# Prompt attention with the values of two heads on the two halves of TensorE's columns

## The chip, the cores and the metric

The kernel runs on one core of one Trainium2 chip. The metric is device time in microseconds (us) of one execution; 3 runs of the kernel before gave 3344.64 us in the median (3341.32 to 3348.79). Engines are named as in the profile: PE is TensorE's matmuls, PEld its weight loads, DVE is VectorE, ACT ScalarE, POOL GpSimd and SP SyncE.

## The reference

The program is one step of a decoder of two layers over a prompt of 1024 tokens and 8 sample requests. Only the attention of the prompt is touched. Layer 0 has 8 query heads of 64 dimensions in 2 key/value groups and three branches whose results are weighted by gates; layer 1 has 16 heads, a window of 128 and a learned sink for each head. All is fp32.

```python
# layer 0, per query block (nsa_attend)
s_c = einsum('bqgrd,bngd->bgrqn', q, kc) * scale           # 63 compressed keys
p_c = masked_softmax(s_c, c_end[None, :] <= q_pos[:, None])
s_s = einsum('bqgrd,bgqkjd->bgqrkj', q, k_sel) * scale + bias   # selected blocks, causal
s_w = einsum('bqgrd,bwgd->bgrqw', q, kw) * scale + wbias        # window of 512
return gates[..., 0:1] * o_c + gates[..., 1:2] * o_s + gates[..., 2:3] * o_w
# layer 1 (swa_attend): window of 128, with a sink
m = maximum(max(s, axis=-1), sink)
e = exp(s - m)
p = e / (sum(e, axis=-1) + exp(sink - m))
return einsum('bgrnqk,bnkgd->bnqgrd', p, v)
```

With 1024 tokens there are 16 blocks of 64 and 16 are selected, so for the prompt the selected branch is causal attention over all keys.

## The kernel before

`stage_attend` (line 1115) is called twice: from `layer_a` (line 2943) for layer 0, here the NSA call, and from `layer_c_mix` (line 1516) for layer 1, the SWA call. Everything around it, the projections, the other mixers and the feed-forward layers, stays as it is.

The work is a list of tasks. A task is one tile of 128 queries, one head and one branch; there are 8 query tiles, so 192 tasks in the NSA call (compressed, selected, window for each head) and 128 in the SWA call. A task of the selected branch in tile i has i + 1 key tiles of 128 keys, one of the window branch at most 5, one of the compressed branch 63 keys in one tile, one of the SWA call 2 (1 in tile 0). Scores are made negated, so that the softmax's maximum is a minimum.

Each engine runs its own program over the steps t, in an order written out by hand, with semaphores between the engines:

- PE at step t makes the scores of task t (two fp32r matmuls for each 512 keys, a high and a low part of the keys, line 1307), then transposes the probabilities of task t - 2 (line 1325, at most four key tiles into one PSUM bank, two banks in turn), then multiplies the transposed probabilities of task t - 3 with the values (line 1345). There the probabilities are the stationary operand (128 keys by 128 queries), and 65 columns move: 64 values and a column of ones, which gives the sum of the softmax. The scores wait until the exponential of task t - 2 has read its two banks (line 1298).
- VectorE adds the bias to the scores in PSUM and takes the minimum, for the keys nearest to the diagonal with a table (256 keys, line 1385), for those far from it by a reduction (selected, line 1384) or with a mask (window from tile 4 on, line 1382).
- ScalarE takes the exponential out of PSUM into one of three buffers in SBUF (line 1441). It also rounds the queries of the next tile for fp32r (`split_queries`, called at the step where t mod the tasks of a tile is 4).
- `copy_groups` (line 1205) copies the transposed probabilities out of their banks, the even groups on ScalarE, the odd ones on VectorE, ahead of the exponential of that step on ScalarE and behind the minimum of that step on VectorE.
- A unit is 2 heads with their 3 branches (6 tasks) in the NSA call, 4 heads (4 tasks) in the SWA call. After its last values VectorE takes the sums, inverts them, multiplies with the gates and scales the heads (lines 1401 to 1416). In the NSA call GpSimd adds the three branches (lines 1282 and 1287). The heads then lie with the queries on the partitions, and at the end of a tile PE turns them, 128 features at a time (line 1325 too, from `obuf`), for the output projection.

At the start GpSimd lays the values out beside their columns of ones (lines 1256 to 1266), while bias tables are loaded by DMA.

Of the kernel before, what the change touches and what calls it, by code (L numbers as in the profile page):

```python
# [18 lines left out]
ALU = mybir.AluOpType  # L19
ACT = mybir.ActivationFunctionType  # L20
AX = mybir.AxisListType.X

P = 128
# [1091 lines left out]
def stage_attend(k, qT, n_heads, branches, oT, gates, space, probs_space, prefetch=None):  # L1115


    nc = k.nc
    nb = len(branches)
    per_group = n_heads // G  # L1120
    tasks = [(i, h, b) for i in range(TT) for h in range(n_heads) for b in range(nb)]
# [7 lines left out]
    feat = n_heads // 2  # L1129
    VW = HD + 1  # L1130
    widest = 2 * P if swa else TT * P
# [11 lines left out]
    n_steps = n + 6  # L1143
    groups, of_step, of_task, of_tile = [], [], {}, {}
    for t in range(n_steps):
        mine = []
        if 0 <= t - 2 < n:
            m = len(key_tiles(t - 2))
            for g0 in range(0, m, 4):
                of_task[t - 2] = len(groups)  # L1150
                mine.append(len(groups))
                groups.append((t - 2, None, g0, min(4, m - g0)))
        if t >= 6 and (t - 5) % per_tile == 0:
            i = (t - 5) // per_tile - 1
            for f0 in range(0, feat, 4):
                of_tile[i] = len(groups)
                mine.append(len(groups))
                groups.append((None, i, f0, 4))
        of_step.append(mine)

    with ExitStack() as st:
        btab, pt = space(n_heads, 2 * P), space(2, TT, P)
        pbuf, obuf = probs_space(3, widest), probs_space(2, n_heads * HD)
        vbuf = probs_space(TT, nb - 1 if not swa else 1, G, VW)
        vcmp = k.sb(st, "v_cmp", [P, G, VW])
# [5 lines left out]
        tmp = k.sb(st, "scaled", [P, 2, per_unit, HD])  # L1171
        half = k.sb(st, "half_sum", [P, 2, unit_heads, HD])
# [11 lines left out]
        s_qh, s_q, s_sin, s_ev, s_half, s_o, s_v, s_v0, s_p0 = (k.sem(x) for x in (  # L1184
            "q_high", "q_split", "sink_in_ready", "heads_scaled", "half_summed", "heads_out", "values_laid",
            "values_zeroed", "probs_zeroed"))
# [13 lines left out]
        def unit_out(unit):  # L1200
            i, u = divmod(unit, units_tile)
            c0 = u * unit_heads * HD
            return obuf[:, i % 2, c0:c0 + unit_heads * HD].rearrange("p (h d) -> p h d", d=HD)

        def copy_groups(eng, par, t):
            copy = eng.tensor_copy if par else eng.copy
            for gi in of_step[t]:
                if gi % 2 != par:
                    continue
                task, i, a, m = groups[gi]  # L1210
                bank = k.ps[:, 4 + gi % 2, 0:m * P]
                eng.wait_ge(s_tr, gi + 1)
                if task is None:
                    copy(oT[:, a:a + 4, i * P:(i + 1) * P], bank.rearrange("p (f q) -> p f q", q=P)).then_inc(s_pt[par], 1)
                else:
                    if task >= 2:
                        eng.wait_ge(s_pv, task - 1)
                    copy(pt[:, task % 2, a:a + m, :].rearrange("p a b -> p (a b)"), bank).then_inc(s_pt[par], 1)  # L1218

        with nc.Block() as block:  # L1220
# [10 lines left out]
            def _(pool):  # L1231
                pool.memset(farmask[:, :], 0.0).then_inc(s_mask0, 1)
                pool.memset(cmask[:, :, :], 0.0).then_inc(s_mask0, 1)
                pool.memset(vcmp[:, :, :], 0.0).then_inc(s_v0, 1)
                pool.memset(vbuf[:, :, :, :, HD:VW], 1.0).then_inc(s_v, 1)
# [18 lines left out]
                pool.wait_ge(s_v0, 1)  # L1254
                laid = 1
                for b, br in enumerate(branches):
                    if br["kind"] == "cmp":
                        pool.memset(vcmp[0:NCK, :, HD:VW], 1.0).then_inc(s_v, 1)
                        dst, src = vcmp[0:NCK, :, 0:HD], br["v"].rearrange("p (g d) -> p g d", d=HD)
                        pool.tensor_copy(dst, src).then_inc(s_v, 1)  # L1260
# [1809 lines left out]
```

## Time and profile before

| | |
|---|---|
| median of 3 runs | 3344.64 us |
| the profiled execution | 3344.84 us, span 3342.6 us |
| PE busy in the span | 2978.1 us (89%) |
| PEld | 2845.0 us (85%) |
| DVE | 1503.2 us (45%) |
| ACT | 958.3 us (29%) |
| POOL | 803.8 us (24%) |
| mean granted clock of PE | 0.918 |

A busy time is the sum of an engine's instructions; matmuls overlap in the pipeline, so two that last 0.27 us each can start 0.11 us apart. The granted clock is 1.00 at 2.4 GHz and 0.50 at 1.2 GHz. An fp32 matmul (not fp32r, not a transpose) appears as two instructions, each with a weight load.

### The profile page before, as it was taken

What the parts mean: (1) busy time and instruction counts of PE and PEld (TensorE: products, weight loads), DVE (VectorE), ACT (ScalarE), POOL (GpSimd) and SP (SyncE); (2) the same over time, 40 slices, a digit from 0 to 9 for tenths busy, and PEclk for the clock granted to TensorE, in tenths of its full rate; (3) what the DMA queues carried; (4) which work ended last, traced back from release to release, by engine and by line L of the source; (5) the groups of instructions that cost most, each with busy time, mean ns of one, the idle gap of its engine ahead of it and who ended that gap; (6) DMA issues with size and microseconds to landing.
All of it is one profiled execution on the core that took longest, in us unless ns stands there. A gap on an engine that the chain in (4) does not pass through costs nothing. (4 is left out here: it accounts for less than half of the span.)

```text
span 3342.6 us, 51241 instructions
## 1 busy us (share of the span) xinstructions
PE 2978.1 (89%) x19604; PEld 2845.0 (85%) x19604; DVE 1503.2 (45%) x3264; ACT 958.3 (29%) x1699; POOL 803.8 (24%) x612
## 2 busy tenths in 40 slices
PE   6997886646999889999999999937879999999999
PEld 5997886346899489999999999917869999999998
DVE  3417763724777433441442443176643441341441
ACT  4213444304555132210211122135633211120111
POOL 1123442502210222222222223152113222222221
PEclk8998998755999889999999999957979999999999
DMA  8224442032000611111111111000011111111112
GB/s 185 54 74 118 149 148 71 0 96 76 1 1 1 252 54 39 47 47 44 50 40 48 44 51 44 27 30 11 1 53 40 47 42 49 50 42 51 40 47 75
DMA packets 270086, 195.90 MB, mean 59 GB/s; under 512 B 56372, under 2 KB 260254, under 8 KB 263375
## 3 DMA queue, kind: packets, MB, share of 16 engines
q1 hardware_dynamic: 262827, 143.17, 15.5%
q0 software_dynamic: 6912, 50.33, 4.3%
q8 instruction: 106, 1.74, 0.2%
q14 instruction: 57, 0.47, 0.1%
q10 hardware_dynamic: 184, 0.20, 0.0%
HBM read 173.49 MB, written 24.39 MB: 59 GB/s over the span
## 5 line engine op out<-in xcount | busy, mean ns | idle before, releaser
L578 PE MATMUL ps<-xf_hi,w_hi 128*128 128x344 f32 x2352 | 756.6, 322 | 9.9 <-POOL w_lo L569 9.9
L580 PE MATMUL ps<-xf_hi,w_lo 128*128 128x344 f32 x2352 | 753.1, 320 | 0.0
L579 PE MATMUL ps<-xf_lo,w_hi 128*128 128x344 f32 x2352 | 752.4, 320 | 0.0
L569 POOL TENSOR_TENSOR w_lo<-w_raw,w_hi 128x1024 fp32r<-128x1024 f32 (+1 forms) x162 | 384.8, 2376 | 1473.7 <-ACT w_hi L565 1473.7
L578 PEld LDWEIGHTS ps<-xf_hi,w_hi 128*128 128x128 f32 x2352 | 443.6, 189 | 11.3 <-issue 11.2
L579 PEld LDWEIGHTS ps<-xf_lo,w_hi 128*128 128x128 f32 x2352 | 443.3, 188 | 0.7 <-issue 0.7
L580 PEld LDWEIGHTS ps<-xf_hi,w_lo 128*128 128x128 f32 x2352 | 443.5, 189 | 0.0
L578 PE MATMUL ps<-hid_hi,w_hi 128*128 128x344 f32 x1056 | 339.4, 321 | 0.0
L580 PE MATMUL ps<-hid_hi,w_lo 128*128 128x344 f32 x1056 | 337.6, 320 | 0.0
L579 PE MATMUL ps<-hid_lo,w_hi 128*128 128x344 f32 x1056 | 336.9, 319 | 0.0
L565 ACT CAST w_hi<-w_raw 128x1024 fp32r<-128x1024 f32 (+1 forms) x162 | 165.6, 1022 | 386.9 <-PE ps L580 384.0
L923 DVE TENSOR_TENSOR hbuf<-ps,rstd 128x344 f32<-128x344 f32 x132 | 67.7, 515 | 353.6 <-PE ps L580 353.6
L822 ACT ACTIVATE conv<-conv 128x1032 f32<-128x1032 f32 x44 | 47.0, 1067 | 606.8 <-DVE conv L935 606.8
L578 PEld LDWEIGHTS ps<-hid_hi,w_hi 128*128 128x128 f32 x1056 | 198.6, 188 | 0.5
L580 PEld LDWEIGHTS ps<-hid_hi,w_lo 128*128 128x128 f32 x1056 | 198.5, 188 | 0.0
L579 PEld LDWEIGHTS ps<-hid_lo,w_hi 128*128 128x128 f32 x1056 | 198.2, 188 | 0.0
L981 DVE TENSOR_TENSOR hT<-hT,ps 128x344 f32 x96 | 49.3, 513 | 285.8 <-PE ps L580 285.8
L2009 PE MATMUL ps<-chunksT,w1s 128*128 128x128 f32 x1024 | 143.8, 286 | 14.4 <-ACT chunksT L2137 13.6
L2009 PEld LDWEIGHTS ps<-chunksT,w1s 128*128 128x128 f32 x1024 | 131.8, 201 | 17.8 <-issue 8.9
L944 DVE TENSOR_TENSOR hid_lo<-conv,hid_hi 128x344 f32 (+1 forms) x132 | 99.9, 757 | 97.0 <-ACT hid_hi L826 97.0
L1942 POOL COPY grouped<-chunks 128x512 f32<-128x512 f32 x128 | 97.5, 769 | 181.4 <-PE ps L2000 165.6
L1345 PE MATMUL ps<-kvT,s_space 128*128 128x65 f32 x1056 | 136.7, 274 | 0.9 <-DVE s_space L1218 0.6
(542 smaller groups left out, 5537.7 us busy)
## 6 DMA issues: line engine op xcount, KB each, us to landing
w_raw<-in_ffn_w_up_dram SPq DMA_DIRECT2D x44, 512.0 KB, 3.8
w_raw<-in_ffn_w_gate_dram SPq DMA_DIRECT2D x44, 512.0 KB
w_raw<-in_ffn_w_down_dram SPq DMA_DIRECT2D x32, 448.0 KB, 3.6
w_raw<-in_ffn_w_down_dram SPq DMA_DIRECT2D x16, 512.0 KB, 3.8
w_raw<-in_a_w_in_dram SPq DMA_DIRECT2D x14, 512.0 KB, 3.9
w_raw<-in_c_w_in_dram SPq DMA_DIRECT2D x10, 512.0 KB, 3.9
residual<-hT SPq DMA_DIRECT2D x1, 4128.0 KB, 13.2
hT<-residual SPq DMA_DIRECT2D x1, 4128.0 KB, 13.7
```

What stands on the lines that cost most here:

```text
L565: act.copy(self.parts.hi[:, slot, 0:kt, :], self.raw[:, slot, 0:kt, :]).then_inc(self.s_hi, 1)
L569: pool.tensor_tensor(self.parts.lo[:, slot, 0:kt, :], self.raw[:, slot, 0:kt, :], self.parts.hi[:, slot, 0:kt, :].bitcast(F32), ALU.subtra ...
L578: pe.matmul(psum, w_hi, x_hi, start=(a == 0), stop=False)
L579: pe.matmul(psum, w_hi, x_lo, start=False, stop=False)
L580: ins = pe.matmul(psum, w_lo, x_hi, start=False, stop=(a == kt - 1))
L822: act.activation(z[:, :], z[:, :], ACT.Gelu_apprx_tanh).then_inc(s_gelu, 1)
L923: dve.tensor_tensor(hb[:, 2 + c * CH:2 + (c + 1) * CH], k.ps[:, c, 0:CH], r[:, chunk(c)], ALU.mult).then_inc(s_free, 1)
L944: dve.tensor_tensor(hid.lo[:, bass.ds(it, 1), chunk(c)], z[:, chunk(c)].unsqueeze(1), hid.hi[:, bass.ds(it, 1), chunk(c)].bitcast(F32), AL ...
L981: dve.tensor_tensor(h, h, k.ps[:, 3 * s + c:3 * s + c + 1, 0:CH], ALU.add).then_inc(s_free, 1)
L1345: ins = pe.matmul(out, pt[:, v % 2, x, :], value, start=(x == 0), stop=(x == len(kts) - 1))
L1942: pool.tensor_copy(R[:, x, :].rearrange("p (s d) -> p s d", d=HD), src[:, x // 2, x % 2]).then_inc(s_r, 1)
L2009: ins = pe.matmul(sums(x)[:, h * P:(h + 1) * P], w1s[:, x // 2, 4 * half + a, :], xT[:, n % NXT, a, :], start=(half == 0 and a == 0), stop ...
```

## The change

The tasks of a tile are reordered: two heads of the same group go in turn through each branch, so tasks 2j and 2j + 1 share their keys and values. The values become the stationary operand (keys by 64 columns) and the transposed probabilities move (128 queries). The output of the even head goes to PSUM partitions 0 to 63, that of the odd head to 64 to 127: the heads come out with their features on the partitions, two heads below each other, as the output projection wants them. They are made at every odd step for tasks t - 5 and t - 4, and the transposes for task t - 3.

The sum of the softmax now comes from the exponential (`accum_out`). VectorE writes the biased scores to one of four buffers in SBUF, and the exponential works in place there, so scores wait for the minimum of task t - 2 and no longer for its exponential. Far keys of the selected branch go through the same add-and-minimum with a column of zeros. Since the queries now lie along the free dimension, the factors have to be spread over partitions: for each unit a group of matmuls (factors repeated over 64 columns, times the identity) writes them into a bank of the transposes, a copy takes them to `spread`, and VectorE multiplies the heads with it. The turning of the heads at the end of a tile and the laid-out values go.

```diff
-    tasks = [(i, h, b) for i in range(TT) for h in range(n_heads) for b in range(nb)]
+    tasks = [(i, 2 * pair + odd, b) for i in range(TT) for pair in range(n_heads // 2) for b in range(nb)
+             for odd in range(2)]
...
-    n_steps = n + 6
+    n_steps = n + 7
...
-        if 0 <= t - 2 < n:
+        if 0 <= t - 3 < n:
...
-        if t >= 6 and (t - 5) % per_tile == 0:
-            i = (t - 5) // per_tile - 1
-            for f0 in range(0, feat, 4):
-                of_tile[i] = len(groups)
-                mine.append(len(groups))
-                groups.append((None, i, f0, 4))
+        unit = (t - 4) // per_unit - 1
+        if (t - 4) % per_unit == 0 and 0 <= unit < n_units:
+            mine.append(len(groups))
+            groups.append((None, unit, 0, blocks))
...
+        btab, pt = space(n_heads, 2 * P), probs_space(4, most, P)
+        pbuf = [space(most * P), space(most * P), probs_space(most * P), k.sb(st, "probs", [P, most * P])]
+        spread = probs_space(2, blocks, P)
+        sums = k.sb(st, "row_sums", [P, 3, per_unit])
...
         def heads_out(unit):
-            return k.ps[:, 6 + unit % 2, 0:per_unit * VW].rearrange("p (a c) -> p a c", c=VW)
+            return k.ps[:, 6 + unit % 2, 0:blocks * P].rearrange("p (a q) -> p a q", q=P)
+        def factors(unit, slot):
+            return fac[:, unit % 2, slot:slot + 1].to_broadcast([P, HD])
...
# PE
                         if t >= 2:
-                            pe.wait_ge(s_exp, t - 1)
+                            pe.wait_ge(s_max, t - 1)
...
+                        if task is None:
+                            pe.wait_ge(s_fac, unit + 1)
+                            for x in range(m):
+                                for odd in range(2):
+                                    ins = pe.matmul(bank[odd * HD:(odd + 1) * HD, x * P:(x + 1) * P], factors(unit, 2 * x + odd),
+                                                    k.ident[:, :], start=True, stop=True)
+                            ins.then_inc(s_tr, 1)
+                            continue
...
-                    if 0 <= t - 3 < n:
+                    if 0 <= t - 4 < n and t % 2 == 1:
+                        first = t - 5
...
-                        out = heads_out(unit)[:, slot, :]
+                        keys = NCK if width(first) == NCK else P
                         for x, kti in enumerate(kts):
-                            value = vcmp[:, g, :] if width(v) == NCK else vbuf[:, kti, max(0, b - 1), g, :]
-                            ins = pe.matmul(out, pt[:, v % 2, x, :], value, start=(x == 0), stop=(x == len(kts) - 1))
+                            for odd in range(2):
+                                out = heads_out(unit)[odd * HD:(odd + 1) * HD, slot // 2, :]
+                                ins = pe.matmul(out, value(branches[b], kti, g), pt[0:keys, (first + odd) % 4, x, :],
+                                                start=(x == 0), stop=(x == len(kts) - 1))
...
# VectorE
+                        dst = pbuf[t % 4]
                         dve.wait_ge(s_sc, t + 1)
+                        if t >= 4:
+                            dve.wait_ge(s_tr, of_task[t - 4] + 1)
...
+                                far = bc(farmask[:, P:P + 1], [[0, w - near]])
                                 if kind == "win" and i >= 4:
-                                    link(biased_min(sc[:, 0:w - near], farmask[:, 0:w - near], -4 * NEG, first))
-                                else:
-                                    link(dve.tensor_reduce(first, sc[:, 0:w - near], AX, ALU.min))
+                                    far = farmask[:, 0:w - near]
+                                link(biased_min(dst[:, 0:w - near], sc[:, 0:w - near], far, -4 * NEG, first))
...
-                    if t >= 4 and (t - 3) % per_unit == 0 and (t - 3) // per_unit <= n_units:
+                    unit = (t - 2) // per_unit - 1
+                    if (t - 2) % per_unit == 0 and 0 <= unit < n_units:
...
+                            link(dve.tensor_scalar(tot[:, par, :], sums[:, unit % 3, :], 1e-30, None, ALU.max))
...
+                    unit = (t - 5) // per_unit - 1
+                    if (t - 5) % per_unit == 0 and 0 <= unit < n_units:
...
+                        dve.tensor_tensor(out, heads_out(unit), spread[:, unit % 2, :, :], ALU.mult).then_inc(s_ev, 1)
...
# ScalarE
-                        if t >= 3:
-                            act.wait_ge(s_tr, of_task[t - 3] + 1)
-                        act.activation(pbuf[:, t % 3, 0:width(t)], scores(t), ACT.Exp, scale=-1.0,
-                                       bias=negm[:, unit % 3, slot:slot + 1]).then_inc(s_exp, 1)
+                        act.activation(pbuf[t % 4][:, 0:width(t)], pbuf[t % 4][:, 0:width(t)], ACT.Exp, scale=-1.0,
+                                       bias=negm[:, unit % 3, slot:slot + 1],
+                                       accum_out=sums[:, unit % 3, slot:slot + 1]).then_inc(s_exp, 1)
```

## Rows read from the trace of the kernel before

**Rows 1.** Busy by window, NSA tiles 0, 4: PE, PEld, DVE, ACT, POOL, clock, DMA.
```profile
788.40:820.20 31.80, 28.38 (x137) 27.68 (x138) 15.50 (x84) 16.19 (x47) 7.86 (x15) 0.50 0.37 138
...
909.90:953.70 43.80, 43.80 (x355) 41.63 (x354) 31.56 (x108) 25.14 (x50) 6.18 (x10) 1.00 0.00 1
```
**Rows 2.** Busy time by window: one query tile of the SWA call.
```profile
2377.00:2399.60 22.60, 19.78 (x138) 18.56 (x138) 14.53 (x58) 14.17 (x33) 4.71 (x2) 0.85 0.01 1
```
**Rows 3.** Instruction groups by shape, NSA call: busy us, mean ns, idle before.
```profile
L1345 PE MATMUL ps<-kvT,s_space 128*128 128x65 f32 x1056 | 136.7, 274 | 0.9 <-DVE s_space L1218 0.6 <-ACT s_space L1218 0.4
...
L1325 PE MATMUL ps<-ident,kvT 128*128 128x128 f32 x624 | 109.8, 288 | 2.8 <-POOL kvT L1287 2.6 <-DVE s_space L1218 0.2
...
L1345 PE MATMUL ps<-v_cmp,s_space 128*128 128x65 f32 x128 | 23.4, 267 | 0.0
```
**Rows 4.** Instruction groups by shape, SWA call.
```profile
L1345 PE MATMUL ps<-probs_space,attend_space 128*128 128x65 f32 x480 | 79.6, 291 | 5.4 <-ACT attend_space L1218 2.0 <-DVE attend_space L1218 1.9
...
L1325 PE MATMUL ps<-ident,probs_space 128*128 128x128 f32 x304 | 63.4, 303 | 15.4 <-ACT attend_space L1218 14.1 <-DVE probs_space L1408 1.0 <-DVE attend_space L1218 0.3
```
**Rows 5.** Timeline of PE's weight loads, tile 7: start us, length us, what, count.
```profile
1078.76 0.86 PEld L1325 LDWEIGHTS ps<-ident,kvT 128*128 128x128 f32 x8
...
1081.29 1.87 PEld L1345 LDWEIGHTS ps<-kvT,s_space 128*128 128x128 f32 x16
```
**Rows 6.** Timeline of PE in the sample stage, four transposes and two products.
```profile
1107.18 0.66 PE L2726 MATMUL ps<-ident,win_rows 128*128 128x128 f32 x4
1107.77 1.07 PE L2730 MATMUL ps<-win_kT,qb 128*64 128x512 f32 x2
1108.77 0.66 PE L2726 MATMUL ps<-ident,win_rows 128*128 128x128 f32 x4
```
**Rows 7.** Timeline of PE, sample stage, eight transposes and four products.
```profile
1153.42 1.09 PE L2765 MATMUL ps<-ident,sel_rows 128*128 128x128 f32 x8 [1.47 <-DMA sel_rows<-in_cache_nsa_sel_dram,sel_index]
1154.44 1.93 PE L2753 MATMUL ps<-sel_kT,qb 128*64 128x512 f32 x4
1156.30 1.09 PE L2765 MATMUL ps<-ident,sel_rows 128*128 128x128 f32 x8
```
**Rows 8.** Timeline of PE at line 2061, outputs on two partition halves.
```profile
353.20 0.65 PE L2061 MATMUL ps<-hids,w2c 64*64 64x256 f32 x4
```
**Rows 9.** Timeline of ACT at line 205, an activation that also sums.
```profile
14.88 0.18 ACT L205 ACTIVATION_READ_ACCUMULATOR hT<-xt 128x1 f32 x1
15.10 1.06 ACT L205 ACTIVATE hT<-xt 128x1024 f32<-128x1024 f32 x1
```
**Rows 10.** Instruction groups of DVE by shape, NSA call.
```profile
L1363 DVE CUSTOM_DVE_ANT_0 ps<-ps,s_space,negmax_far 128x256 f32<-128x256 f32 x96 | 47.3, 493 | 3.4
L1218 DVE COPY s_space<-ps 128x512 f32<-128x512 f32 x43 | 29.6, 689 | 7.1 <-PE ps L1325 7.1
...
L1363 DVE CUSTOM_DVE_ANT_0 ps<-ps,farmask 128x384 f32<-128x384 f32 x32 | 18.1, 566 | 23.7 <-PE ps L1307 23.3
```
**Rows 11.** Timeline of ACT at the start of an SWA tile.
```profile
2399.26 1.03 ACT L1426 CAST q_split<-cqT 64x1024 fp32r<-64x1024 f32 x1
...
2402.45 0.37 ACT L1218 COPY attend_space<-ps 128x256 f32<-128x256 f32 x1
```
**Rows 12.** Timeline of PE's weight loads, same place.
```profile
2402.87 1.02 PEld L1325 LDWEIGHTS ps<-ident,probs_space 128*128 128x128 f32 x8 [2.59 <-ACT attend_space L1218]
```
**Rows 13.** Timeline of PE's weight loads, steady units of the SWA call.
```profile
2412.65 0.52 PEld L1345 LDWEIGHTS ps<-probs_space,attend_space 128*128 128x128 f32 x4 [0.30 <-DVE attend_space L1218]
...
2414.36 0.19 PEld L1307 LDWEIGHTS ps<-ck_hi,q_split 128*128 128x128 f32 x1 [0.28 <-ACT probs_space L1441]
...
2416.95 0.52 PEld L1345 LDWEIGHTS ps<-probs_space,attend_space 128*128 128x128 f32 x4 [0.30 <-DVE attend_space L1218]
```
**Rows 14.** Timeline of POOL, two units of tile 7.
```profile
1062.37 0.46 POOL L1282 TENSOR_TENSOR half_sum<-scaled 128x128 f32<-128x128 f32 x1 [12.81 <-DVE scaled L1415]
...
1075.29 0.46 POOL L1282 TENSOR_TENSOR half_sum<-scaled 128x128 f32<-128x128 f32 x1 [11.86 <-DVE scaled L1415]
```

More of the change, by code:

```diff
@@ L1209, in copy_groups @@
                     continue
-                task, i, a, m = groups[gi]
+                task, unit, a, m = groups[gi]
                 bank = k.ps[:, 4 + gi % 2, 0:m * P]
@@ L1213, in copy_groups @@
                 if task is None:
-                    copy(oT[:, a:a + 4, i * P:(i + 1) * P], bank.rearrange("p (f q) -> p f q", q=P)).then_inc(s_pt[par], 1)
-                else:
-                    if task >= 2:
-                        eng.wait_ge(s_pv, task - 1)
-                    copy(pt[:, task % 2, a:a + m, :].rearrange("p a b -> p (a b)"), bank).then_inc(s_pt[par], 1)
+                    if unit >= 2:
+                        eng.wait_ge(s_ev, unit - 1)
+                    copy(spread[:, unit % 2, :, :].rearrange("p a q -> p (a q)"), bank).then_inc(s_pt[par], 1)
+                else:
+                    if task >= 4:
+                        eng.wait_ge(s_pv, task // 2 - 1)
+                    copy(pt[:, task % 4, a:a + m, :].rearrange("p a b -> p (a b)"), bank).then_inc(s_pt[par], 1)
         with nc.Block() as block:
@@ L1253, in _ @@
                 pool.wait_ge(s_q, 2)
[L1254 to L1260, printed above, removed]
-                        laid += 2
-                    else:
-                        for g in range(G):
-                            dst, src = vbuf[:, :, max(0, b - 1), g, 0:HD], br["v"][:, :, g * HD:(g + 1) * HD]
-                            pool.tensor_copy(dst, src).then_inc(s_v, 1)
-                        laid += G
-                pool.wait_ge(s_v, laid)
                 for i in range(TT):
@@ L1310, in _ @@
                     for gi in of_step[t]:
-                        task, i, a, m = groups[gi]
+                        task, unit, a, m = groups[gi]
                         if gi >= 2:
@@ L1350, in _ @@
                 link = Chain(dve, s_dve)
-                dve.memset(pbuf[:, :, 0:P], 0.0).then_inc(s_p0, 1)
+                for x in range(4):
+                    dve.memset(pbuf[x][:, 0:P], 0.0).then_inc(s_p0, 1)
                 dve.wait_ge(s_mask, 2)
@@ L1360, in _, with biased_min @@
                     dve.wait_ge(s_sink, 1)
-                def biased_min(sc, table, first, out):
-                    return dve.tensor_tensor_reduce(out=sc, in0=sc, in1=table, scale=1.0, scalar=first, op0=ALU.add,
+                def biased_min(dst, sc, table, first, out):
+                    return dve.tensor_tensor_reduce(out=dst, in0=sc, in1=table, scale=1.0, scalar=first, op0=ALU.add,
                                                     op1=ALU.min, accum_out=out)
@@ L1399, in _ @@
                         if swa:
                             dve.wait_ge(s_esink, unit + 1)
-                            link(dve.tensor_tensor(tot[:, par, :], got[:, :, HD], esink[:, par, :], ALU.add))
+                            link(dve.tensor_tensor(tot[:, par, :], sums[:, unit % 3, :], esink[:, par, :], ALU.add))
                         else:
-                            link(dve.tensor_scalar(tot[:, par, :], got[:, :, HD], 1e-30, None, ALU.max))
-                        link(dve.reciprocal(rec[:, par, :], tot[:, par, :]))
+                            link(dve.tensor_scalar(tot[:, par, :], sums[:, unit % 3, :], 1e-30, None, ALU.max))
@@ new lines, in _ @@
+                    unit = (t - 5) // per_unit - 1
+                    if (t - 5) % per_unit == 0 and 0 <= unit < n_units:
+                        i, u = divmod(unit, units_tile)
+                        dve.wait_ge(s_pv, (unit + 1) * blocks)
+                        group = next(gi for gi, x in enumerate(groups) if x[1] == unit)
+                        dve.wait_ge(s_pt[group % 2], group // 2 + 1)
+                        if swa:
+                            out = oT[:, u * blocks:(u + 1) * blocks, i * P:(i + 1) * P]
+                        else:
```

109 lines of the change are left out of this document (48 added, 61 removed).

## The prediction

> **What bounds the kernel now.** I read the page first: PE is busy 89% of the span and the chain that ended last runs through PE, most of it in the large matmuls of the linear stages, which the change leaves alone. So only the two calls of `stage_attend` can move the time: the NSA call (tiles 0 to 7 from about 788 to 1100 us) and the SWA call (about 2267 to 2440 us). Next I read the busy time by query tile. In tile 4 of the NSA call PE is busy for all of 43.8 us and DVE for 31.56 us; tile 0 runs at a granted clock of 0.50 [rows 1]. So the NSA call is bound by PE from the middle tiles on, with DVE at 72% behind it. The SWA call is different: a tile of 22.6 us has 19.8 us of PE at a mean clock of 0.85 [rows 2]; the missing time lies at the start of each tile, where ScalarE rounds the next queries from 2399.26 to 2402.45 and only then copies transposed probabilities, while PE sits idle for 2.59 us [rows 11, 12]. In the steady units of four tasks, 4.30 us apart, PE still waits 0.28 and 0.30 us [rows 13].
>
> **What a value matmul costs before.** An fp32 matmul is two instructions in the trace. The NSA call has 1056 + 128 of them, so 592 key tiles times heads, and 624 transposes, of which 32 turn the summed heads; the SWA call has 480, so 240, and 304 transposes, of which 64 turn the heads [rows 3, 4]. Sixteen weight loads of values take 1.87 us; less the 0.19 us of the last, 15 steps, that is 0.112 us each or **0.224 us a key tile and head**; the same for transposes gives (0.86 - 0.14) / 7 = 0.103 to 0.109 us; I take 0.109 [rows 5].
>
> **What a value matmul costs after.** Now the values are the stationary operand, 64 columns wide, and 128 queries stream. The price of streaming and of going between full-width and half-width work stands in the sample stage, where four transposes and two 64-column fp32 matmuls of 512 columns repeat every 1108.77 - 1107.18 = 1.59 us, and eight and four of them take 1156.30 - 1153.42 = 2.88 us [rows 6, 7]. If the work is w and the two changes of width cost s, w + s = 1.59 and 2w + s = 2.88: w = 1.29, **s = 0.30 us** for in and out. From w, 512 columns take (1.29 - 4 x 0.109) / 2 = 0.43 us, so 128 columns 0.107 to 0.109 us and a whole fp32 matmul 0.218 us. Do the halves of two heads run side by side? Line 2061 writes to partitions 0 to 63 and 64 to 127 in turn: four instructions of 256 columns end within 0.65 us [rows 8]. At 0.43 us for 512 columns four in a row would stream for 4 x 0.215 = 0.86 us, before the last one's way through the array. So they overlap, and I take **0.218 us a key tile for both heads**, with 0.436 us as the other bound (no overlap).
>
> The Trainium skill, TensorEngine Tiling (Array Packing), section Tiling Modes, says that changing the tiling mode drains TensorE, without a price. It speaks against this change, and rows 6 and 7 agree: 0.30 us a round trip. Were the switch free, the sums below would be 224 x 0.30 = 67 us lower.
>
> **PE's work, part by part.** NSA call: removed 592 x 0.224 = 132.6 us and 32 x 0.109 = 3.5 us. Added: 296 x 0.218 = 64.5 us of paired values; a switch for each of 96 pairs of tasks, 28.8 us; and for each of 32 units a group that spreads the factors (six half-width matmuls with the identity, 3 x 0.218) with its own switch, 32 x 0.954 = 30.5 us. Net 123.8 - 136.1 = **-12 us**. Per unit, with N key tiles over the three branches, it is 1.75 - 0.23 N: +1.1 us in tile 0 (N = 3), even at N = 7 to 8, -0.8 us in tile 4 (N = 11), -1.4 us in tile 7 (N = 14).
> SWA call: removed 240 x 0.224 + 64 x 0.109 = 60.7 us; added 120 x 0.218 + 64 x 0.30 + 32 x (0.436 + 0.30) = 69.0 us. Net **+8 us**.
>
> **The other engines.** ScalarE's exponential now also sums: a read of the accumulator follows it. In line 205 the next instruction starts 15.10 - 14.88 = 0.22 us after that read starts [rows 9], so up to 0.2 us for each of 192 + 128 tasks; ScalarE has room for it (25 of 44 us in a tile) [rows 1]. VectorE's far part of a selected row changes from a reduce to the add-and-minimum form and its read, at about the same price (0.566 us for 384 columns) plus some 0.1 us. Scores written to SBUF instead of PSUM: no row shows that form; bounds -0.1 to +0.1 us a task, I take 0. The factor chain is the same three small operations, the product has the same size, and the spread's copy (0.4 to 0.55 us a unit, an estimate from the 0.69 us for 512 columns) takes the place of the copy of turned heads. GpSimd's laying out of values goes; it ran while the first scores waited for bias tables, so nothing is gained. No DMA is added or moved. VectorE gets a wait for the transposes of four tasks back before it overwrites their buffer; PE issues those one step before the scores that VectorE waits for anyway, so it never comes last, and nothing queued behind it is later. ScalarE loses its wait for the transposes of three tasks back.
>
> **What is late next.** Values now run on odd steps alone; an even step holds only scores and transposes. The transposes have two PSUM banks, and the copies out of them go to ScalarE and VectorE in turn, each behind that engine's work on the newest scores. Tile 4, step with the first selected scores: PE then has left, before it needs the window copies, 5 transposes (0.55 us), the next scores and one transpose. One head of tile 4 takes 43.8 / 8 = 5.5 us; less 11 x (0.224 + 0.109), 1.8 us are for three scores, so 0.7 us at most for the large ones. That is 1.3 us of cover. VectorE needs 0.2 us to see the scores end (an estimate: four transposes last 0.66 us [rows 6], so the last ends 0.33 us after it starts and 0.2 us after its 0.109 us of streaming), 0.57 + 0.49 us for far and near part [rows 10], then the copy, 0.69 us for four key tiles and some 0.3 us for one (an estimate from it): 1.6 to 1.95 us. So PE waits 0.3 to 0.7 us, where before it had 1.1 us of values between. The same happens where selected and window transposes of successive steps meet at the two banks (a copy of 0.69 us against one short score of two 0.11 us loads: 0.5 us), and where the factor chain and the product sit ahead of a copy. Going through a unit of six steps in both parities of the banks, I get 1.2 us of waits a unit in tiles 4 and 7. The same working puts the unit before at 0.2 us over what is measured, so I take 1.0 us: 16 units x 1.0 = **+16 us** in tiles 4 to 7, and about 0.4 us for each of 12 units in tiles 1 to 3, **+5 us**; tile 0 has the half clock, which doubles what is added there, **+2 us**. In tile 7, where the unit is 1075.29 - 1062.37 = 12.9 us [rows 14], -1.4 + 1.0 leaves a small gain; in tile 4, -0.8 + 1.0 a small loss; tiles 0 to 2 lose about a microsecond a unit.
> SWA: the scores no longer wait for the exponential (0.28 us a unit goes), but one of two value pairs waits for its copy as before (0.3 us); the rounding of queries holds the copy for its group as it does now, and PE stands one short step earlier at it, +0.5 us for each of 7 tiles. So +8 - 9 + 4 = **+3 us**.
> Tails: after the last values, sums, reciprocal and factors are done already and the heads need no turning (4 x 0.109 + 0.69 us): about -2 us in each call, **-4 us**.
>
> **Sum.** -12 + 16 + 5 + 2 + 3 - 4 = **+10 us**, against the profiled execution's own 3344.84 us (span 3342.6 us and 2.2 us around it; the median of the runs is 3344.64 us): **3355 us**. About 0.2%, 6.7 us, is what can be told from no change.
>
> **Rivals.**
> *The copies keep up.* TensorE's work alone sets the time: scores that wait for the minimum alone, and transposes a step later, give slack enough. Then NSA is -12 + 2 - 2, and SWA loses its 0.58 us of waits in 32 units: 8 - 18 - 2. Together -24 us: 3321 us. For it: VectorE is at 72% and ScalarE at 57% in tile 4 [rows 1]. Against it: both are in order, and the bursts fall on the same steps. If tile 0 also left the 0.50 clock earlier, a few more us go.
> *About even.* Half the waits: 3345 us.
> *The halves run one after the other* at 128 rows (line 2061 has 64 rows): (296 + 96 + 120 + 64) x 0.218 = +126 us; PE would then cover the copies, -25 us: about 3455 us. It decides as soon as two half-width instructions start a full 0.107 us apart. Against it: rows 8.
> *VectorE or ScalarE becomes the bound* in tiles 1 to 3 and in SWA, where each of 16 exponentials a tile gets up to 0.2 us longer beside the 3.2 us of rounding [rows 11]: twice the waits, 3385 us.
>
> **Chances.** The forecast's case, slower by 7 to 30 us, 0.36; VectorE or ScalarE bound 0.10; no overlap 0.05; even 0.22; copies keep up 0.27. Hence slower 0.51, same 0.22, faster 0.27. The range 3317 to 3388 leaves out the no-overlap case, the far end of the fast one (0.08) and of the slow one (0.05), together 0.18; the forecast's own range is 3345 to 3375.
>
> **What would show it.** Right: half-width value matmuls in pairs a few ns apart, 0.22 us a key tile; about 0.15 us lost at each change of width; PE's idle time before transposes and values put down to the copies out of the transposes' banks, most in tiles 1 to 6; tile 7 shorter, tiles 0 to 2 longer; PE busy below 95% where it was 100%. Wrong: PE still at 100% in the middle tiles (the copies keep up), or pairs 0.1 us apart (no overlap), or a switch far from 0.30 us, or a granted clock that rises well before tile 1.

## The result, and the profile after

The changed kernel took 3364.37 us in the median of 8 runs (3356.93 to 3369.0), the kernel before 3344.76 us (3340.23 to 3352.67) beside it: a ratio of **1.0061, 95% interval 1.0048 to 1.0074**. It is slower by 20 us; forecast were +10 us, range 3317 to 3388. The profiled execution took 3364.66 us, span 3362.7 us.

By calls, from the first score matmul to the first matmul of the stage behind: the NSA call went from 312.7 to 331.0 us, +18.3 (forecast +9); the SWA call from 190.9 to 189.7 us, -1.2 (forecast +1). The other 3 us of the span lie in lines that the change leaves alone.

Busy time by window in the kernel before, NSA tiles 1 to 7 and SWA tiles 1 to 7 (from the last product of tile 0 to the last of tile 7; columns as in [rows 1]):

```profile
820.20:1097.20 277.00, 273.92 (x2181) 258.30 (x2179) 202.11 (x687) 152.19 (x300) 40.76 (x68) 0.99 0.01 1
...
2289.40:2437.90 148.50, 129.23 (x932) 119.22 (x931) 98.97 (x390) 92.95 (x215) 28.25 (x12) 0.91 0.00 1
```

The same of the changed kernel: NSA tile 0, tiles 1 to 7, SWA tiles 1 to 7, and as answers to [rows 1, 2] NSA tile 4 and one SWA tile:

```profile
802.70:826.60 23.90, 23.90 (x129) 17.10 (x129) 11.14 (x58) 12.60 (x50) 2.72 (x6) 0.51 0.01 2
826.60:1116.70 290.10, 262.71 (x2488) 208.19 (x2488) 196.28 (x760) 172.03 (x470) 40.73 (x68) 1.00 0.01 2
...
2310.00:2458.80 148.80, 128.19 (x1104) 94.11 (x1104) 104.67 (x395) 104.28 (x330) 28.27 (x12) 0.92 0.01 1
923.90:970.90 47.00, 41.97 (x396) 34.04 (x394) 30.85 (x119) 27.59 (x74) 6.19 (x10) 1.00 0.01 1
2377.00:2399.00 22.00, 18.91 (x160) 13.90 (x160) 15.48 (x59) 15.82 (x50) 4.71 (x2) 0.92 0.00 1
```

In NSA tiles 1 to 7 PE is busy 11.2 us less and idle 24.3 us more (27.4 against 3.1). Tile 4, 43.8 us of PE in 43.8 before, is now 42.0 in 47.0. PE now waits in every tile, so its work alone no longer gives the time.

What PE waits for in these tiles (line <- releaser: total us, times, longest; 1319 transposes, 1338 values, 1228 copies out of the transposes' banks):

```profile
PE ps L1319 <- DVE kvT L1228: 11.0, 23, 0.7
PE ps L1338 <- DVE kvT L1228: 7.2, 19, 0.8
PE ps L1319 <- ACT kvT L1228: 6.9, 11, 1.2
```

One such place in tile 4 on PE's timeline, a transpose, a pair of values, the next scores:

```profile
941.72 0.33 PE L1319 MATMUL ps<-ident,s_space 128*128 128x128 f32 x1 [0.58 <-DVE kvT L1228]
941.98 1.31 PE L1338 MATMUL ps<-kvT,kvrows 128*64 128x128 f32 x20
943.22 0.49 PE L1298 MATMUL ps<-k_win_hi,q_split 128*128 128x512 f32 x1
```

Twenty half-width matmuls, ten pairs, take 1.31 us; less the last one's 0.27 us and some 0.05 us at the start, nine steps remain, 0.11 us a pair. Had they been one behind the other, it would be 2.2 us. From the transpose's start to the scores' start are 1.50 us; 0.109 + 10 x 0.109 = 1.20 us are work, and 0.30 us go to the two changes of width. That is a place right behind a wait.

By shape, the values over the NSA call and the SWA call, beside [rows 3, 4]:

```profile
L1338 PE MATMUL ps<-kvT,kvrows 128*64 128x128 f32 x1056 | 73.8, 283 | 7.9 <-DVE kvT L1228 7.2
...
L1310 PE MATMUL ps<-ident,factors 128*64 128x128 f32 x384 | 30.7, 299 | 0.7 <-DVE kvT L1228 0.4 <-DVE factors L1412 0.2
...
L1338 PE MATMUL ps<-probs_space,ckvrows 128*64 128x128 f32 x480 | 46.0, 315 | 3.5 <-DVE probs_space L1228 3.0 <-ACT probs_space L1228 0.5
```

As many instructions as before cover the values in 73.8 us of busy time where it was 136.7: the pairs overlap.

### The profile page after: what moved, and what is told of

It reads as the page before. It is cut to its first block and busy times, and to the rows that moved or that the text cites. A ratio compares the mean times of both kernels' runs of the same rounds, so it can differ in the third digit from the quotient of the medians.

```text
span 3362.7 us, 53029 instructions
## 1 busy us (share of the span) xinstructions
PE 2973.6 (88%) x20148; PEld 2764.0 (82%) x20148; DVE 1500.1 (45%) x3354; ACT 997.2 (30%) x2039; POOL 801.3 (24%) x600
## 5 line engine op out<-in xcount | busy, mean ns | idle before, releaser
L578 PEld LDWEIGHTS ps<-xf_hi,w_hi 128*128 128x128 f32 x2352 | 443.8, 189 | 11.3 <-issue 11.2
L981 DVE TENSOR_TENSOR hT<-hT,ps 128x344 f32 x96 | 49.3, 513 | 285.8 <-PE ps L580 285.8
L379 PE MATMUL ps<-xa_hi,w_hi 128*128 128x344 f32 (+1 forms) x360 | 117.5, 326 | 9.1 <-DVE s_space L1748 4.5
```

What stands on the lines that cost most here:

```text
L379: ins = pe.matmul(psum, w(a), x(a), start=(a == 0 and n == 0), stop=(a == kt - 1 and n == 2))
L578: pe.matmul(psum, w_hi, x_hi, start=(a == 0), stop=False)
L981: dve.tensor_tensor(h, h, k.ps[:, 3 * s + c:3 * s + c + 1, 0:CH], ALU.add).then_inc(s_free, 1)
```

## The experiments

Windows of all kernels, in us, cut like those above (tile 0 from the first product on); the medians are of the runs, the windows of one profile each:

| kernel | median | ratio to before (95%) | NSA tile 0 | NSA tiles 1-7 | SWA tile 0 | SWA tiles 1-7 |
|---|---|---|---|---|---|---|
| before | 3344.76 | | 18.5 | 277.0 | 12.8 | 148.5 |
| changed | 3364.37 | 1.0061 (1.0048, 1.0074) | 23.9 | 290.1 | 15.8 | 148.8 |
| e1 | 3381.24 | 1.011 (1.009, 1.013) | 23.8 | 307.6 | 15.9 | 148.4 |
| e2 | 3376.2 | 1.0107 (1.0087, 1.0127) | 24.9 | 307.1 | 18.7 | 144.0 |
| e3 | 3392.13 | 1.0148 (1.0124, 1.0171) | 23.9 | 322.6 | 15.5 | 150.5 |
| e4 | 3331.14 | 0.9966 (0.9947, 0.9985) | 18.2 | 274.1 | 12.7 | 141.5 |
| e5 | 3345.75 | 1.0007 (0.9993, 1.0021) | 23.6 | 280.2 | 14.2 | 143.9 |
| e6 | 3391.49 | 1.0151 (1.0137, 1.0164) | 20.6 | 292.7 | 16.3 | 181.5 |
| e7 | 3324.4 | 0.9946 (0.9933, 0.996) | 13.7 | 275.3 | 10.6 | 137.4 |
| e8 | 3327.14 | 0.9944 (0.993, 0.9958) | 20.5 | 257.0 | 15.4 | 156.3 |
| e9 | 3342.06 | 0.9998 (0.9988, 1.0009) | 24.5 | 274.6 | 21.5 | 135.9 |
| e10 | 3292.33 | 0.9859 (0.9843, 0.9876) | 13.3 | 262.1 | 13.4 | 121.9 |
| e11 | 3296.81 | 0.9871 (0.9856, 0.9886) | 19.6 | 257.6 | 11.0 | 123.5 |

**e1: VectorE's copies ahead of its minimum.**

```diff
                 for t in range(n_steps):
+                    copy_groups(dve, 1, t)
                     if t < n:
...
-                    copy_groups(dve, 1, t)
```

> The changed kernel with one edit: VectorE makes its copy of transposed probabilities before the minimum of the newest scores, not after it. Theory (in tiles 1 to 7 of the NSA call PE stands idle for some 24 us more than before, and it waits there for copies that are queued behind the minimum): VectorE's half of the copies comes 0.5 to 1.1 us earlier, PE's idle time in tiles 1 to 7 falls by a third to a half, 8 to 13 us, and the whole goes to about 3354 us (3351 to 3358). Rival (the minimum is what PE needs soonest, since the scores of two steps later wait for it): the wait moves from the transposes to the scores, and the time stays at 3364 us within 3 us or goes up.

3381 us: the theory fell. The wait went round to the other engine. PE's waits in NSA tiles 1 to 7:

```profile
PE ps L1319 <- ACT kvT L1228: 17.3, 18, 2.3
PE ps L1319 <- DVE kvT L1228: 5.2, 8, 0.8
...
PE ps L1298 <- DVE negmax L1358: 2.4, 9, 0.5
```

At the transposes VectorE's copies are waited for 6 us less and ScalarE's 10 us more. VectorE's program now stands at its copy until PE has made the transposes (its waits in these tiles, the changed kernel and e1):

```profile
DVE kvT L1228 <- PE ps L1319: 15.7, 27, 1.9
```

```profile
DVE kvT L1228 <- PE ps L1319: 93.7, 75, 3.8
```

So the minimum is later, ScalarE's exponentials wait for it 82 us in these tiles, not 45, and on ScalarE the next copy stands behind that exponential. More than half of the 17 us is the clock: between 940 and 1040 us, where the changed kernel has 1.00, this one was granted 0.90 in the mean. That is 20 us at 0.50, which cost some 10 us (an estimate).

**e2: one change of width for the spread and the values.**

```diff
-        unit = (t - 4) // per_unit - 1
+        unit = (t - 5) // per_unit - 1     # spread on the step of the values; product at t - 6
```

> The changed kernel with one edit: the group that spreads a unit's factors comes one step later, so that it stands right before a pair's values and PE goes to half-width columns and back once for both; the product comes one step later too. That takes away 32 + 32 changes of width. Theory (a round trip costs 0.30 us of PE, and PE's own work is the larger part of the time): 64 x 0.30 = 19 us less work, of which the waits for copies eat a third at most: 3346 to 3352 us. Rival (the copies set the pace and PE's work beside them is free): 5 us at most, 3359 to 3364 us.

3376 us, beyond both. The spread is the third group of a step for two banks, and what had been 0.6 us of waits before the spread in these tiles became 16.8 us (PE's waits, NSA tiles 1 to 7):

```profile
PE ps L1310 <- ACT kvT L1228: 9.5, 10, 1.9
...
PE ps L1310 <- DVE kvT L1228: 7.3, 9, 1.5
```

A wait can also be followed by a lower clock. Windows of 2 us: in the first PE has 0.57 us of work beside a wait of 1.43 us, in the second the grant begins to fall, and in the third it is 0.50:

```profile
916.00:918.00 2.00, 0.57 (x6) 0.41 (x7) 1.51 (x5) 1.93 (x4) 0.00 (x0) 1.00 0.00 0
918.00:920.00 2.00, 2.00 (x22) 1.66 (x19) 0.79 (x3) 1.34 (x5) 0.00 (x0) 0.79 0.00 0
920.00:922.00 2.00, 1.81 (x10) 1.54 (x8) 0.89 (x4) 0.92 (x3) 0.57 (x2) 0.50 0.00 0
```

It need not be: e9 below has a wait of 1.7 us for a copy, and kept 1.00 over tiles 1 to 7. The changes of width themselves did get cheaper: the count of PE's work in the next section finds 7 us less at full clock, against 14 us more of waits and 10 us lost to the clock.

**e3: one head, then the other.**

```diff
-                        for x, kti in enumerate(kts):
-                            for odd in range(2):
+                        for odd in range(2):
+                            for x, kti in enumerate(kts):
```

> The changed kernel with one edit: a pair's values go through all key tiles of the first head, then through all of the second, so that no half-width matmul stands next to one on the other half. Theory (the halves run side by side, two instructions in 0.103 us): each instruction now takes its own 0.10 us, 416 key tiles x 0.205 us = 85 us more PE work, and the waits for copies, some 25 us, are partly covered by it: 3425 to 3450 us. Rival (what counts is the number of weight loads, or PE waits so much that values are free): less than 25 us more, under 3390 us.

3392 us, 28 us more than the changed kernel, between the two. The halves do run side by side, but my price was too high. Two pairs on the timeline, over two key tiles and over six, in the changed kernel:

```profile
834.52 0.66 PE L1338 MATMUL ps<-kvT,kvrows 128*64 128x128 f32 x8
...
973.10 1.53 PE L1338 MATMUL ps<-kvT,kvrows 128*64 128x128 f32 x24
```

The same in e3:

```profile
833.00 0.66 PE L1338 MATMUL ps<-kvT,kvrows 128*64 128x128 f32 x8
...
996.34 2.45 PE L1338 MATMUL ps<-kvT,kvrows 128*64 128x128 f32 x24
```

Less the last 0.27 us, the long one takes 0.095 us an instruction, where pairs take 0.055. It isn't 0.109, because the second head's first four instructions start beside the first head's last four. With two key tiles a head has no more than four, and nothing is lost. So the loss falls on the long pairs: by start times 0.27 us with three key tiles, 0.92 with six, 1.36 with eight, over NSA tiles 1 to 7 some 34 us, of which 32 us show in the time. In the SWA call, whose pairs have two key tiles, it is 0.3 us, and 1.7 us show. Waits hide next to nothing of it.

**e4: the kernel before, with its biased scores in SBUF.**

```diff
-                            pe.wait_ge(s_exp, t - 1)
+                            pe.wait_ge(s_max, t - 1)
...
+                        dst = pbuf[:, t % 3, :]    # minimum writes it, exponential works in place
+                            dve.wait_ge(s_tr, of_task[t - 3] + 1)
```

> The kernel before with one part of the change alone: the biased scores go to SBUF, the exponential reads them there, and the next scores wait for the minimum, not for the exponential. Values, transposes and units stay as they were before. Theory (before, PE was busy all the time in the middle tiles of the NSA call, and only the SWA call waited 0.28 us a unit for the exponential): the NSA call stays as it is, the SWA call gains 32 x 0.28 = 9 us at most, 3335 to 3342 us. Rival (the longer form of the minimum's far part and a write to SBUF hold the copies back): no change or slower, 3343 to 3352 us.

3331 us, faster than both kernels, and a little below the theory's range: the SWA call 8.0 us shorter (182.9 us), the NSA call 3.7 us. So this part of the change is a gain, and the loss lies with the rest, the paired values and what comes with them.

**e5: more banks for transposes.**

```diff
+        extra = 2 * (t % 2) + 1
+        narrow = t >= n or width(t) <= 512
+            free = [4, 5] + [extra] * narrow
+            bank = min(free, key=lambda x: user.get(x, -9))      # the one used longest ago
```

> The changed kernel with one edit: where the newest scores fit into one PSUM bank, the other bank of their pair also takes transposes, so that a group of transposes seldom waits for the copy out of its bank; engines, order and copies stay. Theory (in tiles 1 to 7 of the NSA call PE's added idle time stands mostly before transposes that wait for one of only two banks, 11.0 us behind VectorE's copies and 6.9 us behind ScalarE's): more than half of that goes, and the time falls by 10 to 18 us, to 3346 to 3354 us. Rival (a free bank only lets PE run ahead to the values, which wait for the same copies): 3359 to 3366 us, with the idle time now before the values.

3345.75 us, the theory's lower end: 18.6 us of the 20 are gone. The rival has a part of it: with lines 15 or so higher (1334 transposes, 1353 values), the waits at the banks go from 17.9 to 7.1 us, and some move to the values:

```profile
PE ps L1353 <- DVE kvT L1241: 7.2, 21, 0.8
PE ps L1334 <- DVE kvT L1241: 4.7, 7, 0.7
PE ps L1334 <- ACT kvT L1241: 2.4, 3, 0.9
PE ps L1353 <- ACT kvT L1241: 2.3, 2, 1.3
```

**e6: factors spread by transposes.**

```diff
-                            dve.reciprocal(fac[:, par, :], tot[:, par, :])
+                            dve.reciprocal(fac[:, par, :, :], bc(tot[:, par, :], [[1, per_unit], [0, HD]]))
...
-                    ins = pe.matmul(bank[odd * HD:...], factors(unit, 2 * x + odd), ident)
+                    ins = pe.transpose(bank[:, x * P:(x + 1) * P], factors(unit, 2 * x), ident)
```

> The changed kernel with one edit: VectorE writes each factor 64 times beside itself, and PE turns these 128 columns by full-width transposes (three a unit in the NSA call, two in the SWA call) instead of six or four half-width fp32 matmuls. That takes away 64 changes of width and most of the spread's work. Theory (PE's work counts): (0.954 - 0.33) x 32 = 20 us less in the NSA call, (0.736 - 0.22) x 32 = 17 us less in the SWA call, of which the waits for copies and VectorE's longer factors (0.3 us, 64 times) eat about half: 3340 to 3350 us. Rival (the copies set the pace): within 6 us of the changed kernel, 3358 to 3370 us.

3391 us, a miss of both: the SWA call took 33 us more. By shape, VectorE in SWA tiles 2 to 6, of this kernel:

```profile
L1406 DVE RECIPROCAL factors<-sums 128x256 f32<-128x256 f32 x20 | 35.1, 1753 | 0.7
```

A reciprocal of 256 columns takes 1.75 us, that of 4 columns in the changed kernel 0.18; I had put 0.3 us. PE's waits before the spread in SWA tiles 1 to 7 are 24.4 us, where the changed kernel has 1.1. In the NSA call, where a multiplication does the widening, the call is 1.8 us shorter (329.2 us). PE's work did fall there about as the theory had it, by some 19 us at full clock in tiles 1 to 7 (counted as in the next section); but their mean clock was 0.96, not 1.00, which took back 11 us, and the waits grew by 9 us.

**e7: the values one step later.**

```diff
-                    if 0 <= t - 4 < n and t % 2 == 1:
-                        first = t - 5
+                    if 0 <= t - 6 < n and t % 2 == 0:
+                        first = t - 6
```

> The changed kernel with one edit: the values of a pair come one step later, on the even steps, where the group that spreads the factors already stands. So their copies have a step more, and 64 changes of width are shared. Theory (both waits and switches cost): the waits before the values, some 10 us in the NSA call, and up to 19 us of switches go: 3338 to 3350 us. Rival (as when the spread was moved: the time that is won is lost again at the two banks of the transposes, and the granted clock falls in between): 3360 us or more.

3324 us, 40 us below the changed kernel, below the theory's range and below before. In NSA tiles 1 to 7 no wait before the values is left on PE, the spread waits 8.1 us, the transposes 13.0:

```profile
PE ps L1319 <- DVE kvT L1228: 8.1, 9, 1.1
PE ps L1310 <- DVE kvT L1228: 8.1, 13, 0.9
PE ps L1319 <- ACT kvT L1228: 4.9, 11, 1.0
```

Tiles 1 to 7 of the two calls give 26 us (table), the tiles 0 some 15 in this profile, where the clock rose sooner: NSA and SWA tile 0 of this profile,

```profile
799.90:813.60 13.70, 12.84 (x123) 9.67 (x122) 10.33 (x58) 10.97 (x46) 2.74 (x6) 1.00 0.01 3
...
2263.40:2274.00 10.60, 9.05 (x83) 6.57 (x82) 8.76 (x45) 8.73 (x33) 0.51 (x1) 1.00 0.00 1
```

**e8: e5, e6 and e7 together.** The edits are theirs.

> The changed kernel with three edits together: the spare banks for transposes, the factors spread by full-width transposes, and the values one step later. Theory (waits for banks and copies, and changes of width, are what the paired values pay): the waits go down to a few us and PE's work falls by some 36 us in both calls, so that the time comes to 3310 to 3330 us, below the kernel before and about at the one that only keeps its scores in SBUF (3331 us). Rival (another engine, VectorE at about 70%, is next): 3335 to 3350 us.

3327 us, within the theory's range by two errors that cancel: NSA tiles 1 to 7 fell to 257.0 us, and the SWA call kept the long reciprocal (156.3 us).

**e9: e7 with 64 changes of width more.** The spread at t - 5 and the product at t - 6 as in e2, on top of e7.

> The kernel with the values one step later (3324 us), and the group that spreads the factors one step later too, so that it stands on an odd step by itself again: 64 changes of width more, nothing else. Theory (a change of width and back costs 0.30 us, and now that the values no longer wait for their copies, PE's work decides): 64 x 0.30 = 19 us at most, some of it under the waits that are left: 3332 to 3343 us. Rival (what made that kernel fast was the step of slack alone): 3321 to 3328 us.

3342 us, 18 us more and in the theory's range, but not for its reason. NSA tile 0 and tiles 1 to 7, SWA tile 0 and tiles 1 to 7:

```profile
800.40:824.90 24.50, 23.13 (x134) 16.44 (x134) 11.64 (x62) 13.22 (x51) 2.73 (x6) 0.59 0.01 2
824.90:1099.50 274.60, 256.39 (x2480) 205.53 (x2480) 201.73 (x755) 172.18 (x467) 40.96 (x68) 1.00 0.01 2
2276.00:2297.50 21.50, 18.52 (x102) 13.14 (x99) 11.23 (x45) 12.15 (x40) 4.72 (x2) 0.58 0.00 1
2297.50:2433.40 135.90, 117.81 (x1086) 88.34 (x1085) 99.57 (x388) 101.88 (x320) 23.64 (x10) 0.96 0.01 2
```

Tiles 1 to 7 take 274.6 and 135.9 us, with e7 275.3 and 137.4: 56 changes of width more cost nothing in the end, though 28 in each call are 8.4 us of drains. The edit also moves the spread's use of a bank by a step, so what is seen is the sum of both. In NSA tiles 1 to 7 the count of the next section finds 8.5 us more work at full clock and 8 us less of waits. The longest wait left there:

```profile
PE ps L1310 <- ACT kvT L1228: 6.4, 10, 1.7
```

All of the 18 us is in the two tiles 0, where the clock stayed at 0.50 longer.

**e12: e7 once more, for its clock.**

> The kernel with the values one step later, unchanged, for a second trace of it. In its first trace the granted clock of tile 0 of the NSA call rose at about 799 us and not at 824, and tile 0 took 13.7 us and not 24. Theory (what the kernel does sets when the clock rises, and the 18 us to the kernel with its own switch again are this): the same rise by 805 us and tile 0 within 2 us of 13.7 us, in the SWA call 10.6 us within 2 us. Rival (the rise falls by chance on either place, and the 18 us are no property of the edit): tile 0 of one call takes over 20 us, or 15 us in the SWA call.

3326 us against 3350 us of before beside it (one run each), and neither of the two:

```profile
800.60:817.40 16.80, 16.09 (x124) 12.09 (x123) 10.59 (x60) 11.39 (x46) 2.75 (x6) 0.78 0.01 2
817.40:1093.10 275.70, 253.68 (x2490) 208.65 (x2490) 197.38 (x759) 172.50 (x474) 40.94 (x68) 0.99 0.01 2
2269.60:2283.80 14.20, 13.18 (x84) 9.62 (x83) 8.84 (x43) 8.66 (x33) 0.60 (x1) 0.66 0.00 1
2283.80:2421.20 137.40, 117.04 (x1104) 93.70 (x1104) 98.29 (x395) 104.72 (x330) 28.33 (x12) 0.93 0.01 2
```

Tiles 1 to 7 repeat within 0.4 us; the tiles 0 took 3.1 and 3.6 us more than in the first trace, and 7 to 8 us each less than in e9. So some microseconds of a tile 0 are chance, and comparisons of waits are made on tiles 1 to 7.

**e10: e5 and e7 together.**

> The kernel with the values one step later (3324 us), with the spare banks for transposes as well. Theory (in its NSA call PE still waits 13 us before transposes and 8 us before the spread groups, all for a bank whose copy isn't made): about half of these go, 3310 to 3318 us. Rival (with the values a step later the copies' engines are what PE waits for, not the banks): 3320 to 3326 us.

**3292 us, 1.4% below before and the fastest of all**, and 18 us below the theory's range. Beside [rows 1, 2], NSA and SWA tiles 1 to 7:

```profile
809.70:1071.80 262.10, 249.09 (x2486) 205.90 (x2484) 195.72 (x759) 172.02 (x474) 40.87 (x68) 1.00 0.01 2
...
2260.90:2382.80 121.90, 108.82 (x1101) 88.31 (x1099) 92.42 (x394) 102.32 (x330) 28.40 (x12) 0.97 0.01 2
```

In NSA tiles 1 to 7 the two edits give 9.9 and 14.8 us alone and 28.0 together, in SWA tiles 1 to 7 4.9, 11.4 and 26.9. In the SWA call a part is the clock, 0.97 where the changed kernel has 0.92. That each edit takes away the place to which the other's wait moves fits the waits shown at e5 and e7. Against e4, which has its scores in SBUF but no paired values, e10 is 36 us faster by the ratios, 39 by the medians; whether a spare bank would help e4 as well was not run.

**e11: e10 with the turned factors in the NSA call alone.**

> The values one step later and the spare banks, with the factors spread by full-width transposes in the NSA call alone; in the SWA call they are spread by half-width matmuls as in the change. Theory (the reciprocal over 256 columns, 1.75 us instead of 0.18, was what made the SWA call of the spread by transposes 33 us longer; in the NSA call the multiplication over 384 columns costs little): the NSA call takes 294 us as in the kernel of three edits, the SWA call 170 to 173 us, so 3345 - 19 - 19 = 3307 us, 3302 to 3314. Rival (the SWA call lost to the missing half-width spread in another way, or the NSA call's gain depends on the clock's state at its start): 3318 us or more.

3297 us, below the theory's range. The call-wise part holds (SWA tiles 1 to 7 123.5 us, no longer 156.3), so the wide reciprocal was what e6 lost by. Against e10 NSA tiles 1 to 7 gain 4.5 us and tile 0 loses 6.3.

## Why the prediction was right, and what was mis-sized

Busy time is no clean measure of PE's work here: a matmul with nothing behind it is shown with 0.27 to 0.33 us, where the next could start after 0.11, so a part of each wait counts as busy. Start times separate the two better. For each kind of step from one PE instruction to the next (transpose to transpose, scores to transpose, and so on), the time that it takes in these traces when nothing is waited for is counted as work, and what goes beyond it as wait. This is an estimate; another cut moves the split within one kernel by up to 5 us, the differences between kernels by about 2 us. NSA tiles 1 to 7, in us:

| kernel | work | of it lost to the 0.50 clock | wait |
|---|---|---|---|
| before | 264 | 1 | 12 |
| changed | 249 | 0 | 40 |
| e1 | 258 | 10 | 48 |
| e2 | 252 | 10 | 54 |
| e3 | 284 | 2 | 37 |
| e5 | 251 | 2 | 29 |
| e6 | 242 | 11 | 49 |
| e7 | 241 | 2 | 33 |
| e9 | 248 | 0 | 25 |
| e10 | 239 | 0 | 22 |

- **Direction and cause: right, and shown.** Paired values save PE less than copies with less cover cost. e5 and e7 give the copies more banks or more time; the loss goes and turns into a gain. e7 also shares changes of width, but e9 gives those back, and tiles 1 to 7 stay as short.
- **Price of a pair (0.218 us a key tile for two heads): right.** The two instructions of a pair start 6 to 36 ns apart, the next pair 0.109 us later.
- **Price of a change of width (0.30 us): right**, as the timeline at 941.72 shows for a place behind a wait; elsewhere it is nearer 0.25 us (the same sum over start times, median of 79 places in NSA tiles 1 to 7 of e10). The Trainium skill, TensorEngine Tiling (Array Packing), section Tiling Modes, has the drain at such a change, and this row agrees, with 0.30 us for both ways. By the table, in e9, 28 of them add some 8.5 us of work to that of e7 at full clock, 0.30 us each, and yet no time, since the waits shrink by about as much.
- **PE's work: right.** By the formula tiles 1 to 7 lose 12 + 4.4 = 16.4 us (tile 0 has the 4.4); by the table they lose 15. In e10, where the spread shares 28 changes, 8.4 us more should go, 24.8 in all; it is 25 by the table.
- **Waits on copies: this term was mis-sized.** Tiles 1 to 7 were given 16 + 5 = 21 us; the table has 28 us more than before. In tiles 1 to 3 it is some 5 us, as predicted. In tiles 4 to 7 it is some 23 us where 16 were put: 1.4 us a unit, where the working had found 1.2 and 1.0 was taken. Idle time alone (7.4 and 16.9 us more) leaves out the waits that count as busy.
- **Tile 0: right in size, in part by luck.** +5.4 us from its first product on, against 4.4 + 2; its clock stayed at 0.51 to the end, as it had at 0.50. But a half clock that doubles what is added, in the prediction's words, makes 8.8 of the 4.4, not 6.4.
- **Tile by tile:** tile 7 was to be slightly shorter and is (46.7 against 49.3 us), tile 4 slightly longer (47.0 against 43.8, more than thought). Tiles 1 and 2 were to lose some 4 us each and lost 2.5 and 1.7. Tile 7 before and after:

```profile
1047.90:1097.20 49.30, 48.41 (x395) 46.01 (x393) 32.99 (x98) 22.61 (x40) 3.64 (x8) 1.00 0.00 1
```

```profile
1070.00:1116.70 46.70, 42.47 (x428) 34.52 (x426) 29.31 (x98) 23.91 (x58) 3.64 (x8) 1.00 0.01 1
```

- **SWA: right in sum** (-1.2 against +1): +3.0 us in tile 0 and +0.3 in tiles 1 to 7, -2.2 before the first product and -2.3 behind the last. The two terms of the steady units can't be told apart in the changed kernel; that scores no longer wait for the exponential is worth 8.0 us by e4, where I had 9.
- **Tails: right**, -1.4 and -2.3 us behind the last products, where each call was given -2.
- **Other engines.** The exponential's read of its sum takes 0.19 us, as bounded. For scores that go to SBUF I took 0 between -0.1 and +0.1 us; it is about -0.07 (below).
- **Rivals.** "The copies keep up" was no property of this change, but its price, 3321 us, is what e7 reaches with one step of slack (3324 us), and e10 goes below it. The half-after-half rival was priced at +126 us. No run has that case: in e3 the halves still overlap in part, and its 34 us are no test of the price. VectorE and ScalarE didn't become the bound: they are busy for 68% and 59% of tiles 1 to 7.

Open: why the clock of tile 0 rises near 800 us in e7's first trace and e10, at 808 in e12, which is e7 again, and between 818 and 826 us in before, the changed kernel, e9 and e11. Between 796 and 800 us PE is busy all the time in e7 and in e9 alike, and only e7 leaves 0.50 within these 4 us.

## What to carry to other kernels

When a change takes work from the busiest engine, look next at the cover that this work gave: here 1.1 us of values a task (tile 4) stood between a transpose and the need for its copy. Plan a step of slack and a free bank for the copy together, since each alone leaves a part of the wait at the other place (22 us of waits with both, 29 and 33 with one). And test a supposed wait by giving it room; reordering one engine's program (e1) moved it to the other engine and cost the clock besides. Before calling work hidden under waits, look whether the work is there at all: e3 cost less than its price because short pairs lose nothing and long ones still overlap in part, not because PE waited.

## What the runs showed of the hardware that was not expected

- A single wait of 1.43 us was followed by a grant of 0.50 for 7 us (e2). The length of the wait alone doesn't decide it: e9 kept 1.00 in all of tiles 1 to 7 with a wait of 1.7 us among them, as did the changed kernel with waits of up to 1.2 us.
- Two half-width streams issued one behind the other still overlap where they meet: the first four fp32 instructions of the second half started beside the last four of the first (e3). Up to four a half, nothing is lost against pairs (0.66 us for eight instructions in both orders).
- VectorE's read of the minimum takes 83 ns where the scores go to SBUF, and 142 ns where they go back to PSUM; the minimum itself 557 against 566 ns for 384 columns [rows 10]. e4, which has this part of the change alone, has 83 and 557 ns too. Before and after, NSA tiles 1 to 7:

```profile
L1363 DVE DVE_READ_ACCUMULATOR2_ANT negmax<- 128x1 f32 x164 | 23.3, 142 | 0.0
```

```profile
L1358 DVE DVE_READ_ACCUMULATOR2_ANT negmax<- 128x1 f32 x163 | 13.6, 83 | 0.0
```

- VectorE's reciprocal costs 1.75 us for 256 columns, its copy out of PSUM 0.42 us for as many (e6).
